# VectorE's S5 coefficients and sides in four turns of the weave instead of one

## The diff under test

VectorE's block of S5 is cut by three more `yield STEP`: after the coefficients, after the first half of b-bar (with the clearing of its tiles), and after the second half. The masks and the c side follow in the fourth turn. On TensorE and ScalarE S5 takes five empty turns instead of two ahead of its transposes and their copies, so everything of S5 behind that point comes three turns later on all engines. No instruction is added or taken away.

```diff
@@ s5_tensor
     pe, banks = c.side.pe, c.side_banks
-    yield STEP
-    yield STEP
+    for _ in range(5):
+        yield STEP
     yield from pe.wait_ge("s5 sides")
     for n, (src, _) in enumerate(s5_transposed(s)):
```

## The program it belongs to

```python
def s5_mixer(u, a_re, a_im, b_re, b_im, c_re, c_im, d, log_dt, glu_w, glu_b):
    dt = jnp.exp(log_dt.astype(f32))[:, None]
    mag = jnp.exp(a_re * dt)
    lam_re = mag * jnp.cos(a_im * dt)
    lam_im = mag * jnp.sin(a_im * dt)
    den = a_re * a_re + a_im * a_im
    nr = lam_re - 1.0
    coef_re = (nr * a_re + lam_im * a_im) / den
    coef_im = (lam_im * a_re - nr * a_im) / den
    bb_re = coef_re[..., None] * b_re - coef_im[..., None] * b_im
    bb_im = coef_re[..., None] * b_im + coef_im[..., None] * b_re
    bu_re = jnp.einsum('blgh,gph->blgp', ug, bb_re)
    bu_im = jnp.einsum('blgh,gph->blgp', ug, bb_im)
    ...
    _, _, h_re, h_im = lax.associative_scan(_complex_affine_combine, (lr, li, bu_re, bu_im), axis=1)
    y = (jnp.einsum('blgp,ghp->blgh', h_re, c_re.astype(f32))
         - jnp.einsum('blgp,ghp->blgh', h_im, c_im.astype(f32)))
    ...
    y = jax.nn.gelu(y)
    zg = y @ glu_w.astype(f32) + glu_b.astype(f32)
    return zg[..., :D_SSM] * jax.nn.sigmoid(zg[..., D_SSM:])
```

## Baseline

| what | value |
|---|---|
| time, median of 3 runs | 1753.09 us (1752.62 to 1755.78) |
| profiled execution, its own time | 1758.4 us |
| profiled execution, span | 1757.2 us |
| TensorE (PE) busy | 1525.5 us, 87% |
| VectorE (DVE) busy | 1010.5 us, 58% |
| ScalarE (ACT) busy | 785.3 us, 45% |
| GpSimd (POOL) busy | 228.9 us, 13% |
| mean granted TensorE clock | 0.916 |

### One profiled run, no edit

The page is one execution under the profiler, slowest core; times in us unless marked ns, Lnnn a source line. Parts: engine busy times, 40 slices in busy tenths (PEclk is TensorE's granted clock), DMA queues, the critical chain, the costliest instruction groups (busy, mean ns, idle before and its releaser), DMA issues. The chain is left out here.

```text
span 1757.2 us, 21641 instructions
## 1 busy us (share of the span) xinstructions
PE 1525.5 (87%) x8851; PEld 1277.4 (73%) x8851; DVE 1010.5 (58%) x1254; ACT 785.3 (45%) x1142; POOL 228.9 (13%) x337
## 2 busy tenths in 40 slices
PE   2988879997988879998978879989958589999996
PEld 1977769896877769997877777767947466666664
DVE  6567456666565344445474536583344656666665
ACT  3455255445465354444543213423100376666662
POOL 5321100001141000002880002120001000000000
PEclk9899889999898889999999997989959699999998
DMA  9756168776471055654432130202203369999982
GB/s 346 248 200 204 43 213 286 263 269 204 153 274 39 4 189 191 192 192 134 144 116 77 49 108 25 72 25 73 97 0 110 157 245 339 349 342 349 338 312 94
DMA packets 134585, 310.32 MB, mean 177 GB/s; under 512 B 6239, under 2 KB 99766, under 8 KB 114902
## 3 DMA queue, kind: packets, MB, share of 16 engines
q1 hardware_dynamic: 130326, 299.18, 48.7%
q0 software_dynamic: 3584, 8.71, 1.9%
q10 hardware_dynamic: 576, 1.05, 0.2%
HBM read 307.87 MB, written 1.05 MB: 176 GB/s over the span
## 5 line engine op out<-in xcount | busy, mean ns | idle before, releaser
L312 DVE TENSOR_TENSOR mlp_weights_lo<-weights,mlp_weights_hi 128x2048 fp32r<-128x2048 f32 x64 | 146.5, 2291 | 68.1 <-ACT mlp_weights_hi L302 67.1
L3510 DVE TENSOR_TENSOR expert_pair_lo<-weights,expert_pair_hi 128x2048 fp32r<-128x2048 f32 x53 | 119.9, 2290 | 64.3 <-ACT expert_pair_hi L3501 64.3
L253 PE MATMUL bank<-mlp_in_hi,mlp_weights_hi 128*128 128x256 f32 x512 | 147.3, 288 | 10.3 <-DVE mlp_in_lo L696 10.3
L254 PE MATMUL bank<-mlp_in_lo,mlp_weights_hi 128*128 128x256 f32 x512 | 146.9, 287 | 0.0
L255 PE MATMUL bank<-mlp_in_hi,mlp_weights_lo 128*128 128x256 f32 x512 | 146.8, 287 | 0.0
L302 ACT ACTIVATE mlp_weights_hi<-weights 128x2048 fp32r<-128x2048 f32 x64 | 121.9, 1908 | 55.6 <-issue 46.3
L253 PE MATMUL bank<-expert_pair_hi,x_block_hi 128*128 128x512 f32 x280 | 114.0, 407 | 5.3 <-issue 5.3
L255 PE MATMUL bank<-expert_pair_hi,x_block_lo 128*128 128x512 f32 x280 | 110.4, 394 | 0.0
L254 PE MATMUL bank<-expert_pair_lo,x_block_hi 128*128 128x512 f32 x280 | 110.2, 394 | 0.0
L253 PEld LDWEIGHTS bank<-mlp_in_hi,mlp_weights_hi 128*128 128x128 f32 x512 | 100.3, 196 | 12.1 <-issue 11.1
L564 DVE SCALAR_TENSOR_TENSOR ada<-weights,cond,ada 128x2048 f32<-128x2048 f32 x42 | 100.1, 2384 | 2.1 <-DMA weights<-in_w_ada 1.5
(11 more groups left out here) (739 smaller groups left out, 3849.2 us busy)
## 6 DMA issues: line engine op xcount, KB each, us to landing
weights<-in_w_ada SPq DMA_DIRECT2D x48, 1024.0 KB, 5.3
weights<-in_w_in SPq DMA_DIRECT2D x45, 1024.0 KB, 5.4
weights<-in_expert_w_gate SPq DMA_DIRECT2D x35, 1024.0 KB, 5.3
weights<-in_w_up SPq DMA_DIRECT2D x32, 1024.0 KB, 5.5
weights<-in_w_down SPq DMA_DIRECT2D x32, 1024.0 KB, 5.2
weights<-in_expert_w_up SPq DMA_DIRECT2D x18, 1024.0 KB, 6.8
weights<-in_expert_w_down SPq DMA_DIRECT2D x18, 1024.0 KB, 7.3
expert_raw<-in_expert_w_up SPq DMA_DIRECT2D x17, 1024.0 KB, 6.3
```

Source lines behind the costliest of these rows:

```text
L253: pe.e.matmul(out, lhsT[0], rhs[0], start=start, stop=False)
L254: pe.e.matmul(out, lhsT[0], rhs[1], start=False, stop=False)
L312: dve.e.tensor_tensor(lo, ring.view(name), hi.bitcast(F32), SUB).then_inc(*dve.mark(*self.key, "low", n))
L3510: dve.e.tensor_tensor(pair[1][:, :, part], expert_raw(s, kind, n), pair[0][:, :, part].bitcast(F32), SUB).then_inc(*dve.mark("expert", "lo ...
```

## A guess before measuring

The program order of three woven chains, above all on TensorE, was taken to bound the kernel. The terms 7.9 + 4 + 2 - 5 = 9 us gave 1744 us, with 1736 to 1752 us in 8 cases of 10.

## On the chip

Change in run time: -0.33%.

| | before | after |
|---|---|---|
| median | 1757.65 us (20 runs) | 1751.41 us (20 runs) |
| fastest and slowest run | 1752.62 and 1762.9 us | 1746.84 and 1753.98 us |
| span of the profiled execution | 1757.2 us | 1746.1 us |
| mean granted TensorE clock | 0.916 | 0.922 |

The ratio is 0.9967, 95% interval [0.9956, 0.9977]: 0.33% faster, 5.8 us of 1757.65 us. The change made the kernel faster, by some six tenths of the 9 us forecast.

The account below looks back on a forecast made before the run.

Parts of the forecast that it names:

- the wait for S5's sides gone: TensorE's 7.92 us wait in front of the S5 transposes, for VectorE's sides, goes; 7.9 us gained.
- clock regained: Behind the transposes' wait, products run faster without the idle time: 3 to 4.7 us back, 4 in the sum.
- the last products filling gaps: S5's last products, three rounds later, fall among the second scan's steps and chunks: 1 to 3 us gained, 2 summed.
- S5's start-up given back: VectorE's 8.3 us wait for S5's first cosines now precedes the scan's chunk updates: 4 to 6 us lost, 5 summed.
- The 7.9 us should vanish nearly whole: At the S5 transposes, TensorE's wait for the sides goes almost entirely, 7.9 us.
- VectorE's half of the step: VectorE, with scan reads and two step updates between the S5 pieces, ends the sides near 1058 us.
- TensorE's half: TensorE runs three further scan rounds and the next gate product, needing the sides only about when they come, near 1058 us.
- The way in which the time could have ended on the other side: S5's start-up idles TensorE on the scan's chunk chain, clock low; S5's end delays the last branch: 1757 us; slower 0.10.

## Review

### Why the prediction was right or wrong

The prediction said 9 us faster (1744 us), as the sum of four terms: the wait for S5's sides gone (7.9 us), clock regained (4 us), the last products filling gaps (2 us), and S5's start-up given back (5 us). The kernel became 5.8 us faster by the ratio 0.9967. The direction and the main mechanism were right; the size missed, because all four terms were off in size and the third in sign.

A part of the distance to the forecast time is no term of the sum. The 1744 us were counted from 1753.09 us, the median of three runs; over 20 runs the kernel before has 1757.65 us. Of the 7.41 us between 1744 us and the measured 1751.41 us, 4.56 us are this baseline and 2.85 us the terms.

**The main cause.** TensorE no longer stands in front of the S5 transposes while VectorE makes the sides in one piece, and the scan's reads on VectorE are no longer held behind them. With S5 three turns late but the block left in one piece, TensorE idled 6.91 us for the scan's read of R2 and the kernel was slower than before, at 1.0027; with the cuts it is at 0.9967. From S5's start (its first table load on ScalarE) to the head sums behind the second scan that is 250.44 against 243.13 us, so the cuts are worth 7.3 us there at equal places of S5.

**"The 7.9 us should vanish nearly whole": the step that failed first.** 4.12 us of the 7.92 us stayed. VectorE's half of the step held: the sides end 17.8 us behind the table load, which is 1058 us on the clock of before, as forecast. TensorE's half did not. The prediction says that TensorE is then about to need them, and gives no durations for the work that it has until then, three turns of scan products and a half gate product. Behind the old wait, where the clock was low, two such turns took 5.1 us and the half product 6.48 us, by which TensorE, done with its turn at 1045.8 us, would be busy until some 1060 us (an estimate from these rows: 6.48 + 1.5 x 5.1 us). In the new order the two turns took 2.9 us and the half product 3.72 us, and TensorE came to the transposes 4 us early. The filler runs faster where it fills the gap than it ran behind the gap.

**Clock regained, 4 us forecast.** 2.8 us were measured: TensorE's busy time between the table load and the head sums fell from 221.00 to 218.20 us for the same instructions. That the clock has to be reckoned with was right. Taking 5.4 us of VectorE's products out of the kernel before brought 10.0 us in this stretch, 5.7 us of it idle time and 4.4 us busy time. In the 13.90 us that follow the 7.92 us wait the granted clock was 0.50, and a half gate product that begins in them took 6.48 us; at the full clock it takes 3.72 us. The Trainium skill, page "TensorE: Matmul & The Clock Gate", section "What's actually happening", has two states for the array's clock, 1.2 and 2.4 GHz, the slower one after idleness. The trace agrees.

**S5's start-up given back, 4 to 6 us forecast.** It did not show in the kernel after: the wait of the second chunk product (a product that applies a chunk's step to the scan's state, and that waits until VectorE has done S5's first rotation) went from 2.32 to 2.47 us. The mechanism is there all the same. With the b-bar products left out of the new kernel, the wait of 4.12 us at the transposes vanished, and the chunk product's wait grew from 2.47 to 5.65 us. So this term and the first one are largely one: of what TensorE doesn't wait for the sides, it waits 3.2 us out of 4.1 for the cosines. I had put them down as a gain of 7.9 and a loss of 5, which is 2.9 us. The measured pair is a gain of 3.8 and a loss of 0.15, which is 3.65 us; that the two come out so near each other is luck, and it hid the error in the sum.

The same run shows that the clock decides the rest. At that chunk product the kernel was 6.1 us ahead of the new one, 5.1 us of it by products at a higher clock, and in the end not at all: ratio 0.9972 against 0.9967. 2.5 us went in the products right behind the grown wait, at 0.53 of the clock against 0.67, and 3.9 us further down, half in products at a lower clock and half in a wait in front of the second scan's powers.

**The last products filling gaps, 1 to 3 us of gain forecast.** This had the wrong sign. With those products alone moved three turns down in the kernel before, it was slower: ratio 1.0032, 2.2 us in the stretch up to the head sums. They fall between turns that wait for VectorE's updates. A step product (one that builds a chunk's step) waits 1.48 us for such an update, ahead of which VectorE has to add the branch, and an adding product waits 0.70 us for the gated result, in that kernel and in the new one alike. The chunk products with gaps of 0.52 us between them, which I had wanted to fill, begin only three turns behind the last of the moved ones. On VectorE the add at 1258.91 us stands ahead of the update whose first half starts at 1259.52 us in the trace of the new kernel. The Trainium skill, page "PSUM — Partial Sum Buffer", section "Engine vs sequencer instructions", says that VectorE's queue is strictly first in, first out. The trace agrees.

How much the late end costs in the new kernel is open. With the cuts kept and the last products back in their old turns the stretch up to the head sums was 2.0 us shorter, but the ratio was 0.9962 [0.9947, 0.9977] against 0.9967, which is the same.

**The sum.** In the stretch up to the head sums TensorE's idle time fell by 0.8 us: 3.8 us less at the transposes, and about 3 us more in small waits, 2.2 us of them the two new ones at the far end. Its busy time fell by 2.8 us. Together 3.6 us. The remaining 2.3 us lie behind it, where all kernels run the same instructions: there the new kernel took 467.91 us and the kernel before 470.19 us. The traces of the five other kernels and of the kernel before lie between 469.79 and 471.40 us. Of the 2.3 us, 0.55 us lie between the first head sum and the product that adds the RWKV branch (22.00 against 21.45 us), and 1.3 us in that product with the gap behind it (18.64 against 17.31 us), whose records are shorter (16.84 against 15.54 us). The kernel with the cuts and with the last products in their old turns needs 23.22 us for the first of these pieces: its second head-sum product took 3.74 us, that of the new kernel 1.98 us. So the clock makes this part, by one execution of each kernel, and why it stands better for one order of the work than for another is not settled.

The way in which the time could have ended on the other side, the start-up landing whole on the chunk chain and S5's end holding up the last branch, did not come about, though S5's late end, moved alone in the kernel before, did cost time (ratio 1.0032).

### What to carry to other kernels

When a gap is to be filled by moving work into it, take the filler's durations from rows at the clock that the filled gap will have, not from rows behind the old gap (here 3.72 against 6.48 us for the same product). Waits on one chain do not add: before counting one as won, look which wait stands behind it, and leave the work of the first out once to see what the second takes; here 3.2 us of a wait of 4.1 us came back at the next one, and at the end nothing was left of the gain. Follow such a gain down the trace at common instructions, since it can be won at one place and lost to the clock at another. A shift by some turns moves the far end of the program too, and what lands between the turns of a chain that goes to and fro between two engines costs time there on the second engine, even where the first has room.

### What the runs showed of the hardware that I had not expected

Work that is the same in every kernel took different times. The table load at S5's start came at 1035.06 us in the trace of after and at 1041.01 us in that of the kernel with the block in one turn, with the others between, though all instructions ahead of it are the same. Between before and after 5.1 of the 5.2 us are there in the first 90 us. In these windows, of before and then of after, TensorE is busy nearly all the time, at 0.87 of its clock in the one and at the full clock in the other:

```profile
50.00:90.00 40.00, 38.50 (x289) 38.35 (x289) 24.41 (x20) 20.03 (x30) 18.40 (x16) 0.87 0.78 273
50.00:90.00 40.00, 38.43 (x325) 38.07 (x323) 24.44 (x20) 25.15 (x44) 21.63 (x23) 1.00 0.88 312
```

The same weights and products thus ran at two speeds (289 products against 325 in the 40 us), and nothing in the two kernels differs there. What sets the one or the other is not known.

Idle time on TensorE cost nearly double its length where the clock fell behind it: 10.0 us for 5.7 us of idle time in the kernel before.
